# Griffin-style decoder step on Trainium2: attention scores from stacked high and low parts, the recurrent output kept whole until attention, the first recurrent tile from the raw input

## The chip, the cores and the metric

The kernel runs on one core of one Trainium2 chip. The metric is the device time of one execution in microseconds. Three runs of the kernel before took 2084.69, 2086.37 and 2089.06 us. A difference of 0.2% (4.2 us) is about what a measurement of this kernel can tell from no change.

## What is computed

One decoder layer on 1024 prompt tokens and 8 sample tokens (1032 columns), model width 1024, all in fp32:

```python
xn = rmsnorm(x, norm_mix)
lru_x, lru_g, q, k, v = split(xn @ w_in)
hs = rg_lru(causal_conv(lru_x))                  # gates, then h = a * h + u along the tokens
y_lru = (hs * gelu(lru_g)) @ w_branch_lru
q, k = rmsnorm(q), rmsnorm(k)                    # per head of 64
for window, dil in ((128, 1), (512, 4), (2048, 16)):     # 8 heads each
    s = q @ k.T * 64 ** -0.5 + bias              # banded blocks of 128 tokens of one residue mod dil
    o, m, l = softmax(s) @ v
y_att = combine_groups(o, m, l) @ w_branch_att
x = x + (sigmoid(..) * y_lru + sigmoid(..) * y_att) @ w_o
x = x + (silu(gate) * up) @ w_ffn_out
```

## The kernel before

Channels lie on partitions, tokens on columns: a tile is 128 channels by 1032 tokens. A product of a weight matrix is cut into **units**: one unit makes one tile of 128 outputs in one half (slot 0 or 1) of the PSUM tensor `ups`, in three parts of 344 columns. To keep fp32 accuracy at the speed of fp32r, every operand is split into a high part (rounded to fp32r) and a low part (the rest); `unit` (L490) multiplies high by high, high by low and low by high, 72 matmuls of 344 columns in a unit of eight input tiles. SyncE (`weights`, L332) loads the weights of a unit into `wraw`, GpSimd (`split`, L450) makes their two parts in `wsp`, TensorE multiplies, ScalarE and VectorE take the result out.

Each engine has its own list of work, written out by hand, and the engines meet at semaphores. The stages, in order:

- **v**: four value units. The first two (L521, tile by tile as x arrives) and the next two use `big2`, x times the norm gain without the factor 1/rms of each token, which is applied to the result (`values_scaled`, L1229). Before them TensorE makes three lines of the attention bias (`bias_line`, L510), which VectorE takes out (L1213, L1215). At its end `big1` holds the normed x in two parts: `normed` (L1234), `normed_hi` on ScalarE (L908), and the low parts on VectorE (L1237) and, of three tiles, on GpSimd (L461).
- **lru**: 8 iterations of two units, each followed by convolution, gates (L560, small fp32 matmuls), decay and scan. `recur` (L1301) ends with the product of the scan and the gelu branch and splits it into `big2[:, 0]` and `big2[:, 1]` (L1315, L1316).
- **qk**: 12 iterations of two units (j = 0, 1), a query or key tile each. ScalarE copies a unit out and squares it (`evac`, L997), VectorE makes the low part of the squares (`square_low`, L1332), TensorE sums the squares over each head (`stats`, L584, L590), ScalarE takes the root (L1012), VectorE the reciprocal (L1339) and the product (L1341), and the tile is stored to DRAM (`store`, L1008).
- **att0, att1, att2**: one for each head group, four iterations (a pair of heads each). A pair takes its value, query, key and bias tiles from DRAM (`value_load`, `query_loads`, `bias_load`, L379 to L387). TensorE works off the weight units of other products (L627) in 48 pieces, and between them in fixed places (`pair`, L618, `PIECES`) the transposes of V (L641), four chunks of scores (L652), transposes of the probabilities (L664) and products with V (L677). A chunk holds two blocks of 128 queries for each of the two heads. A head's channels are on 64 partitions, so its score is one fp32 matmul with 64 rows of the array, of 128 or 256 key columns; on the chip one fp32 matmul is two instructions. `toks` (L262) picks a block's tokens: neighbouring columns in group 0, every 4th in group 1, every 8th in group 2.
- **ylru, merge, wo, up, down**: the branch products, the output product and the feed-forward part. `ylru` reads `big2` and begins after `lru_done` (L753).

## Time and profile before

| | us |
|---|---|
| median of three runs | 2086.37 (2084.69 to 2089.06) |
| the profiled execution: its own time | 2086.76 |
| its span, first to last instruction | 2085.0 |
| PE busy | 2020.2 (97%) |
| VectorE busy | 907.1 (44%) |
| GpSimd busy | 562.0 (27%) |
| ScalarE busy | 509.4 (24%) |

The span is all that the profile can explain; 1.8 us of the execution's own time lie around it. Busy time is the time in which at least one instruction of the engine runs. Matmuls are pipelined: one lasts 320 ns, but in a stream the next begins about 160 ns later, so durations must not be added up; distances from start to start are used instead. PE is the matmul side of TensorE, PEld its loading of stationary operands.

### The profile page before, as it was taken

Reading aid. Unit: us, or ns where it says so; the run is one execution under the profiler, and the core shown is the slowest. Engines: PE = TensorE matmul, PEld = TensorE weight load, DVE = VectorE, ACT = ScalarE, POOL = GpSimd, SP = SyncE. Lnnn points to the kernel's source line nnn. Section 1 sums busy time; section 2 is a strip of 40 time slices with the busy share of each in tenths; the row PEclk is TensorE's granted clock in tenths of the full one; section 3 lists DMA queues with packets and bytes.
Section 4 is the critical chain, followed back from the end, with each engine's and each line's share of the span. In section 5 each row is a group of like instructions: output and inputs, shape, how many; then the busy total and the mean of one; then the engine's idle time right before and its main releaser. Section 6 shows DMA issues by size and latency. Waiting matters only on the chain.

```text
span 2085.0 us, 32283 instructions
## 1 busy us (share of the span) xinstructions
PE 2020.2 (97%) x12884; PEld 1955.8 (94%) x12884; DVE 907.1 (44%) x913; ACT 509.4 (24%) x725; POOL 562.0 (27%) x330
## 2 busy tenths in 40 slices
PE   7899989999989999999989899999999999999999
PEld 7899988999979999999978899999999999999999
DVE  6666666767763232222256464443220333203331
ACT  4366653333334333233311012201100000000000
POOL 3433322222321111111122133233232332323322
PEclk9999999999999999999999999999999999999999
DMA  5211111222233333424377352111111111111112
GB/s 201 93 35 42 43 42 53 98 83 80 80 126 123 125 106 112 132 101 139 109 267 256 125 196 106 41 51 40 50 41 50 50 40 50 41 50 51 40 57 85
DMA packets 71594, 188.42 MB, mean 90 GB/s; under 512 B 9314, under 2 KB 28797, under 8 KB 70781
## 3 DMA queue, kind: packets, MB, share of 16 engines
q1 hardware_dynamic: 41312, 136.97, 19.3%
q10 hardware_dynamic: 30236, 50.82, 6.7%
q8 instruction: 32, 0.52, 0.1%
q14 instruction: 14, 0.11, 0.0%
HBM read 145.09 MB, written 45.81 MB: 92 GB/s over the span
## 4 chain that ended last, share of the span: by engine, by line
PE 89%; DVE 6%; ACT 1%; issue 1%; DMA 1%; POOL 1%; ACTq 0%; SPq 0%; DVEq 0%; POOLq 0%
PE ups L501 64%; PE ups L627 12%; PE ups L652 3%; PE ups L677 3%; PE aux L664 2%; PE aux L566 1%; PE aux L590 1%; PE ups L521 1%; DVE x L1339 1%; PE aux L641 0%; DVE x L1494 0%; ACT x L1085 0%; DVE ext L1227 0%; POOL big L463 0%; DVE x L1309 0%
## 5 line engine op out<-in xcount | busy, mean ns | idle before, releaser
L501 PE MATMUL ups<-big,wsp 128*128 128x344 f32 x9216 | 1482.4, 322 | 19.2 <-POOL wsp L457 8.5
L501 PEld LDWEIGHTS ups<-big,wsp 128*128 128x128 f32 x9216 | 1462.8, 189 | 35.8 <-issue 16.8
L455 POOL CAST wsp<-wraw 128x1024 fp32r<-128x1024 f32 (+2 forms) x160 | 163.6, 1022 | 1465.9 <-issue 725.2
L457 POOL TENSOR_TENSOR wsp<-wraw,wsp 128x1024 fp32r<-128x1024 f32 (+2 forms) x160 | 382.5, 2391 | 12.8
L627 PE MATMUL ups<-big,wsp 128*128 128x344 f32 x1728 | 291.8, 324 | 0.0
L627 PEld LDWEIGHTS ups<-big,wsp 128*128 128x128 f32 x1728 | 272.7, 189 | 5.3 <-issue 5.2
L1339 DVE RECIPROCAL x<-x 128x1024 f32<-128x1024 f32 x24 | 157.3, 6553 | 75.8 <-ACT x L1015 75.8
L1377 DVE SCALAR_TENSOR_TENSOR x<-ups,ext 128x256 f32<-128x256 f32 (+1 forms) x96 | 48.0, 542 | 235.8 <-PE aux L664 147.2
L1190 ACT ACTIVATE ext<-ext 128x1032 f32<-128x1032 f32 x22 | 23.5, 1068 | 482.5 <-DVE ext L1594 482.4
L1596 DVE TENSOR_TENSOR ext<-ups,ext 128x1032 f32<-128x1032 f32 x22 | 27.1, 1234 | 215.4 <-PE ups L501 215.4
L1610 DVE TENSOR_TENSOR x<-ups,x 128x1032 f32 x24 | 29.6, 1233 | 203.7 <-PE ups L501 203.7
L1085 ACT ACTIVATE x<-x,ext 128x128 f32<-128x128 f32 (+1 forms) x192 | 70.9, 440 | 60.2 <-DVE ext L1385 59.9
L1599 DVE TENSOR_TENSOR ext<-ext 128x1032 f32<-128x1032 f32 x22 | 71.1, 3233 | 4.8 <-DVE ext L1596 4.8
L1594 DVE TENSOR_TENSOR ext<-ups,ext 128x1032 f32<-128x1032 f32 x22 | 27.1, 1234 | 105.4 <-PE ups L501 105.1
L652 PE MATMUL ups<-ext 64*128 64x128 f32 (+1 forms) x384 | 67.1, 476 | 4.7 <-DVEq L1362 4.7
L677 PE MATMUL ups<-x 128*128 128x65 f32 x560 | 67.8, 270 | 0.0
L677 PEld LDWEIGHTS ups<-x 128*128 128x128 f32 x560 | 66.8, 192 | 0.0
L652 PEld LDWEIGHTS ups<-ext 64*128 64x128 f32 x384 | 43.5, 281 | 14.6 <-issue 13.1
L1015 ACT ACTIVATE x<-aux,epst 128x1024 f32<-128x1024 f32 x24 | 26.8, 1117 | 121.2 <-PE aux L590 121.2
L1390 DVE COPY x<-ups 128x260 f32<-128x260 f32 x48 | 20.4, 425 | 81.3 <-PE ups L677 81.3
L1075 ACT ACTIVATE x<-aux 128x768 f32<-128x768 f32 (+1 forms) x32 | 28.6, 892 | 82.9 <-PE ups L677 67.3
L1383 DVE TENSOR_REDUCE x<-x 128x2 f32<-128x256 f32 (+1 forms) x96 | 47.6, 539 | 1.7
(189 smaller groups left out, 1165.4 us busy)
## 6 DMA issues: line engine op xcount, KB each, us to landing
wraw<-w_in SPq DMA_DIRECT2D x52, 512.0 KB, 3.5
wraw<-w_ffn_in SPq DMA_DIRECT2D x44, 512.0 KB, 3.2
out_qkv<-x ACTq DMA_DIRECT2D x28, 512.0 KB, 2.7
ext<-out_qkv SPq DMA_DIRECT2D x24, 512.0 KB, 4.4
x<-x_T SPq DMA_DIRECT2D x16, 516.0 KB, 8.2
x<-gate_s SPq DMA_DIRECT2D x16, 516.0 KB, 4.2
wraw<-w_merge SPq DMA_DIRECT2D x16, 512.0 KB, 5.1
wraw<-w_ffn_out SPq DMA_DIRECT2D x16, 512.0 KB, 3.5
```

What stands on the lines that cost most here:

```text
L455: nc.gpsimd.tensor_copy(hi, raw).then_inc(w_hi, 1)
L457: nc.gpsimd.tensor_tensor(lo, raw, hi.bitcast(F32), ALU.subtract).then_inc(w_split[slot], 1)
L501: ins = nc.tensor.matmul(ups[:, slot, c, 0:CH], wsp[:, slot, w, k, :], src[:, a, k, c * CH:(c + 1) * CH], start=(k == 0 and w + a == 0), s ...
L627: ins = nc.tensor.matmul(ups[:, 0, c, 0:CH], wsp[:, slot, w, k, :], big1[:, a2, k, c * CH:(c + 1) * CH], start=(k == 0 and w + a2 == 0), s ...
L652: ins = nc.tensor.matmul(s_bank[:, hh, 256 * m + 256 - P * nk:256 * m + 256], toks(QT, g, b)[hr], toks(KTT, g, b, nk)[hr], start=True, sto ...
L664: ins = nc.tensor.transpose(pt_bank[:, hh, c:c + P], SB[:, hh, c:c + P], ident[:])
L677: ins = nc.tensor.matmul(o_bank[:, at:at + HD + 1], PTS[:, hh, c:c + P], VTOK[:, b + 1 - nk + k, hh, :], start=(k == 0), stop=(k == nk - 1))
L1085: ins = nc.scalar.activation(SB[:, hh, cols], SB[:, hh, cols], ACT.Exp, bias=NM[:, 2 * m + hh:2 * m + hh + 1])
L1339: step.step(nc.vector.reciprocal(rms_t, rms_t))
L1377: ins = nc.vector.scalar_tensor_tensor(SB[:, :, cols], s_bank[:, :, cols], SCALE, BT[:, :, 0:P * nk][:, :, ::-1], ALU.mult, ALU.add)
L1383: ins = nc.vector.tensor_reduce(OT[:, 2 * n + m, :, HD + 1], SB[:, :, cols], AX_X, ALU.max)
L1599: step.step(nc.vector.tensor_tensor(ext[:, 1, 0:NT], ext[:, 0, 0:NT], ext[:, 1, 0:NT], ALU.mult))
```

## The change

- **Scores.** In the qk stage ScalarE also makes the high part of each normed query or key tile (`QH`) and VectorE the low part (`QL`, `query_low`); SyncE stores them to a new DRAM tensor `hs` (`parts_store`), per head the high part on 64 rows and the low part on the next 64. A pair loads, for each of its two heads, the stacked queries `QS`, the stacked keys `KS`, and the keys stacked the other way round, `KX`. A score is then two fp32r matmuls with all 128 rows: `QS` with `KS` and `QS` with `KX`, which together are all four products of parts.
- **Recurrent output.** `recur` writes the product once, as fp32. It is split later: four tiles in the iterations of att1, four in the last iteration of att2 (`lru_part`, ScalarE the high parts, VectorE the low ones), and `ylru` waits for `ul_done`.
- **First recurrent units.** The two units of lru iteration 0 take `big2`, the raw x, and are multiplied by 1/rms afterwards. TensorE waits for all low parts of `big1` only after them (`nlo_done`). GpSimd no longer helps with low parts and sums.
- **Order.** The bias lines stand between the first value tiles and ScalarE takes them out; the norm gain is loaded by SyncE ahead of x; a dummy activation loads ScalarE's table early; the first `stats` of the qk stage come later; the constants of the decay are computed earlier.

The core of the diff:

```diff
-        QT, KTT, VT = ext[:, 2, 0:SEQ], ext[:, 3, 0:SEQ], tmp(2)[:, 0:SEQ]
+        QH, QL = ([big2[:, 1, 4 + 2 * a + j, 0:SEQ] for j in range(2)] for a in range(2))
+        QS, VT = [ext_r[:, 2 + h, 0:SEQ] for h in range(2)], tmp(2)[:, 0:SEQ]
+        KS, KX = ([big2[:, 1, 2 * a + h, 0:SEQ] for h in range(2)] for a in range(2))
+
+        def lru_part(a, k):
+
+            return big2[:, 0, k, :] if a else big2[:, 1, (k + 4) % KT, :]
...
-                    for n, t in enumerate((QT, KTT)):
-                        sp.dma_start(t, qkv_s[ds(i + (12 * n + 4 * g), 1)].rearrange("a p t -> p (a t)")).then_inc(qk_ld, 16)
+                    for h in range(2):
+                        q, k = (hs[ds(i + (12 * n + 4 * g), 1), h] for n in range(2))
+                        sp.dma_start(QS[h].bitcast(F32), q.rearrange("a p t -> p (a t)")).then_inc(qk_ld, 16)
+                        sp.dma_start(KS[h].bitcast(F32), k.rearrange("a p t -> p (a t)")).then_inc(qk_ld, 16)
+                        for a in range(2):
+                            sp.dma_start(KX[h][a * HD:(a + 1) * HD].bitcast(F32), k[:, (1 - a) * HD:(2 - a) * HD].rearrange("a p t -> p (a t)")).then_inc(qk_ld, 16)
...
+                def parts_store(i, j):
+                    sp.wait_ge(ql_done[j], i + 1)
+                    for h in range(2):
+                        for a, t in enumerate((QH[j], QL[j])):
+                            sp.dma_start(hs[ds(i * 2 + j, 1), h, a * HD:(a + 1) * HD].rearrange("a p t -> p (a t)"),
+                                         t[h * HD:(h + 1) * HD].bitcast(F32)).then_inc(hs_stored[j], 16)
...
+                    for n in range(4):
+                        sp.wait_ge(v_stored[n], 16)
                     for j in range(2):
-                        sp.wait_ge(v_stored[j], 16 * 2)
-                    sp.wait_ge(qn_stored[0], 16 * 8)
+                        parts_store(10, j)
+                    sp.wait_ge(hs_stored[0], 64 * 8)
                     query_loads(0, 0)
                     sp.wait_ge(qsl_done[0], 12)
                     value_load(0, 0)
+                    parts_store(11, 0)
                     sp.wait_ge(bt_fill, 16)
                     sp.wait_ge(st_done[1], 13)
                     bias_load(0, 0)
+                    parts_store(11, 1)
...
+                    if name == "qk":
+                        for j in range(2):
+                            parts_store(i - 2, j)
...
-                                sp.wait_ge(qn_stored[j], 16 * 13)
+                                sp.wait_ge(hs_stored[j], 64 * 13)
...
+                        sp.wait_ge(s_mm, i * 4 + 16 * g)
+                        query_loads(i, g)
                         sp.wait_ge(sa_done, i * 4 + (16 * g + 1))
-                        query_loads(i, g)
...
+                if n == 2:
+                    pe.wait_ge(lines_ld, 48)
+                    bias_line(0)
+                    bias_line(1).then_inc(u_ps, 1)
+                if n == 4:
+                    pe.wait_ge(u_sb, 1)
+                    bias_line(2).then_inc(u_ps, 1)
...
-            def normed_ready(c, k):
-                if c == 0:
-                    wait_low(pe, k)
-
-            unit("lru", 0, 0, big1, ready=normed_ready)
-            unit("lru", 0, 1, big1)
+            unit("lru", 0, 0, big2)
+            unit("lru", 0, 1, big2)
             gates(0, 0)
+            pe.wait_ge(nlo_done, KT)
...
-            qk(0, True)
-            with pe.Fori(1, 12) as i:
-                qk(i, False)
+            for c in range(2):
+                unit("qk", 0, 0, big1, parts=(c,))
+                gates(KT - 1, c + 1)
+            unit("qk", 0, 0, big1, parts=(2,))
+            unit("qk", 0, 1, big1)
+            pe.wait_ge(gate_ev, KT * NCH + 1)
+            unit("qk", 1, 0, big1, parts=(0,))
+            stats(0, 0)
+            unit("qk", 1, 0, big1, parts=(1, 2))
+            unit("qk", 1, 1, big1, parts=(0,))
+            stats(1, 0)
+            unit("qk", 1, 1, big1, parts=(1,))
+            stats(0, 1)
+            unit("qk", 1, 1, big1, parts=(2,))
...
-                                    hr = slice(hh * HD, (hh + 1) * HD)
-                                    ins = nc.tensor.matmul(s_bank[:, hh, 256 * m + 256 - P * nk:256 * m + 256], toks(QT, g, b)[hr],
-                                                           toks(KTT, g, b, nk)[hr], start=True, stop=True)
+                                    for keys in (KS[hh], KX[hh]):
+                                        ins = nc.tensor.matmul(s_bank[:, hh, 256 * m + 256 - P * nk:256 * m + 256], toks(QS[hh], g, b),
+                                                               toks(keys, g, b, nk), start=(keys is KS[hh]), stop=(keys is KX[hh]))
...
-                if k == 2:
-                    act.wait_ge(u_sb, 2)
-                    act.dma_start(u_s.rearrange("(g h) n -> h g n", g=NG), u_lines).then_inc(u_stored, 16)
+                if k == 4:
+                    act.wait_ge(u_ps, 1)
+                    nc.scalar.activation(u_lines[:, 0:2, :], aux[0:HG, :, 0:UL], ACT.Copy).then_inc(u_sb, 1)
+                if k == 6:
+                    act.wait_ge(u_ps, 2)
+                    nc.scalar.activation(u_lines[:, 2, :], aux[0:HG, 0, 0:UL], ACT.Copy).then_inc(u_sb, 1)
+            act.wait_ge(u_sb, 2)
+            act.dma_start(u_s.rearrange("(g h) n -> h g n", g=NG), u_lines).then_inc(u_stored, 16)
...
             def store(i, j):
                 act.wait_ge(qn_done[j], i + 2)
+                act.wait_ge(hs_stored[j], i * 64 + 64)
+                nc.scalar.activation(QH[j], tmp(6 + j)[:, 0:SEQ], ACT.Copy).then_inc(qh_done[j], 1)
                 act.dma_start(qkv_s[ds(i * 2 + j, 1), :, :].rearrange("a p t -> p a t"), tmp(6 + j)[:, 0:SEQ]).then_inc(qn_stored[j], 16)
...
+            act.wait_ge(u_done, KT + 1)
+            evac(0, 0)
+            act.wait_ge(lru_done, KT)
+            act.dma_start(O["lru_out"], sout[:]).then_inc(out_done, 16)
+            act.dma_start(O["state_out"], stc[:]).then_inc(out_done, 16)
+            root(0, 0)
+            evac(0, 1)
+            with act.Fori(1, 12) as i:
+                root(i - 1, 1)
                 evac(i, 0)
-                if not first:
-                    store(i - 1, 0)
+                store(i - 1, 0)
                 root(i, 0)
                 evac(i, 1)
-                if not first:
-                    store(i - 1, 1)
...
+            store(11, 0)
             root(11, 1)
-            store(11, 0)
             store(11, 1)
...
+                        if last and n == 4:
+                            act.wait_ge(s_mm, 48)
+                            for k in range(4, KT):
+                                nc.scalar.activation(lru_part(0, k), big2_f32[:, 0, k, :], ACT.Copy).then_inc(uh_done, 1)
...
+                    if g == 1:
+                        act.wait_ge(lru_done, KT)
+                        for j in range(2):
+                            act.wait_ge(hs_stored[j], 64 * 13)
+                        nc.scalar.activation(big2[:, 1, ds(i + 4, 1), :], big2_f32[:, 0, ds(i, 1), :], ACT.Copy).then_inc(uh_done, 1)
...
+                if last:
+                    square_low(0, 0)
+                step.step(nc.vector.tensor_tensor(big2_f32[:, 0, ds(i, 1), :], H, GE, ALU.mult))
                 dve.sem_inc(z_done, 1)
-                step.step(nc.vector.tensor_copy(big2[:, 0, ds(i, 1), :], U))
-                step.step(nc.vector.tensor_tensor(big2[:, 1, ds(i, 1), :], U, big2[:, 0, ds(i, 1), :].bitcast(F32), ALU.subtract))
                 dve.sem_inc(lru_done, 1)
 
...
+            values_scaled(0)
+            values_scaled(1)
+            dve.wait_ge(u_stored, 16)
+            for k in range(6):
+                normed(k)
+                if k:
+                    normed_low(k - 1)
+            normed_low(5)
+            LX0 = ext[:, 1, :]
+            step.step(nc.vector.memset(LX0[:, 0:3], 0.0))
+            dve.wait_ge(unit_done[0], T0["lru"] + 2)
+            nc.vector.tensor_tensor(chunks(LX0[:, 3:3 + NT]), ups_v[0], chunks(rinv), ALU.mult).then_inc(ps_free[0], 1)
+            normed(6)
+            conv(0, LX0)
+            normed(7)
+            normed_low(6)
+            normed_low(7)
...
+            dve.wait_ge(unit_done[1], T0["lru"] + 2)
+            nc.vector.tensor_tensor(chunks(GE), ups_v[1], chunks(rinv), ALU.mult).then_inc(ps_free[1], 1)
+            values_scaled(2)
+            values_scaled(3)
+            dve.wait_ge(vm_done, 4)
+            dve.wait_ge(ps_free[1], T0["lru"] + 2)
+            nc.vector.memset(ext[:, 0, 0:3], 0.0).then_inc(gx_done, 1)
             with dve.Fori(1, KT) as i:
-                step.loop(i, 14, 1)
+                step.loop(i, 12, 1)
...
+            def query_low(i, j):
+                dve.wait_ge(qh_done[j], i + 1)
+                nc.vector.tensor_tensor(QL[j], tmp(6 + j)[:, 0:SEQ], QH[j].bitcast(F32), ALU.subtract).then_inc(ql_done[j], 1)
...
+            normed_qk(0, 0)
+            square_low(0, 1)
+            normed_qk(0, 1)
+            square_low(1, 0)
+            query_low(0, 0)
+            with dve.Fori(1, 11) as i:
+                step.loop(i, 2, 1)
                 normed_qk(i, 0)
                 square_low(i, 1)
+                query_low(i - 1, 1)
                 normed_qk(i, 1)
                 square_low(i + 1, 0)
-            step.end(11)
-            step.loop(11, 2, 11)
+                query_low(i, 0)
+            step.end(10)
             normed_qk(11, 0)
             square_low(11, 1)
+            query_low(10, 1)
+            query_low(11, 0)
             normed_qk(11, 1)
-            step.end(1)
+            query_low(11, 1)
 
...
+                        if last and n >= 4:
+                            for k in (2 * n - 4, 2 * n - 3):
+                                dve.wait_ge(uh_done, k + 1)
+                                nc.vector.tensor_tensor(lru_part(1, k), big2_f32[:, 0, k, :], lru_part(0, k).bitcast(F32), ALU.subtract).then_inc(ul_done, 1)
+                    if g == 1:
+                        dve.wait_ge(uh_done, i + 1)
+                        own = ds(i, 1)
+                        nc.vector.tensor_tensor(big2[:, 0, own, :], big2_f32[:, 0, own, :], big2[:, 1, ds(i + 4, 1), :].bitcast(F32),
+                                                ALU.subtract).then_inc(ul_done, 1)
```

TensorE, from the last gate matmuls of the lru stage (L566 before, L574 after) to the loop of the qk stage; L590 and L595 are `stats`. Before:

```order
L566 MATMUL aux<-x,bd 128x344 x2
L501 MATMUL ups<-big,wsp 128x344 x72
L590 MATMUL aux<-ext_r,bones_r 128x512 x4
L501 MATMUL ups<-big,wsp 128x344 x24
L611 UNCONDITIONAL_BRANCH
```

and after the change:

```order
L574 MATMUL aux<-x,bd 128x344 x2
L508 MATMUL ups<-big,wsp 128x344 x120
L595 MATMUL aux<-ext_r,bones_r 128x512 x4
L508 MATMUL ups<-big,wsp 128x344 x72
L595 MATMUL aux<-ext_r,bones_r 128x512 x4
L508 MATMUL ups<-big,wsp 128x344 x24
L595 MATMUL aux<-ext_r,bones_r 128x512 x4
```

The first `stats` moved behind 48 more matmuls, and the third stands only 24 matmuls behind the second.

SyncE's queue, from the weights of the first att0 units to the last transfer ahead of the loop. Before (the same pieces, the tensors are `ext` for queries, keys and bias, `x` for values):

```order
L337 DMA wraw<-w_in 128x1024 x2
L384 DMA ext<-out_qkv 128x1024 x2
L380 DMA x<-out_qkv 128x1024
L387 DMA ext<-bt_s 128x2x256
L419 UNCONDITIONAL_BRANCH
```

and after the change (`hs<-big` are stores of parts):

```order
L340 DMA wraw<-w_in 128x1024 x2
L400 DMA hs<-big 64x1024 x8
L388 DMA ext_r<-hs 128x1024
L389 DMA big<-hs 128x1024
L391 DMA big<-hs 64x1024 x2
L383 DMA x<-out_qkv 128x1024
L400 DMA hs<-big 64x1024 x4
L394 DMA ext<-bt_s 128x2x256
L400 DMA hs<-big 64x1024 x4
```

The four loads in rows L388 to L391 come twice, for two heads; the repeated rows are left out. Loads of values and bias now stand behind stores of the last tiles' parts.

## Rows read from the trace of the kernel before

**Rows 1.** Windows of stages: us, each engine's busy us (instructions), PE clock, DMA share, GB/s.

```profile
0.00:97.00 97.00, 79.24 (x440) 73.52 (x441) 70.82 (x63) 39.04 (x44) 41.94 (x24) 0.95 0.43 153
97.00:291.00 194.00, 194.00 (x1157) 184.63 (x1156) 123.89 (x133) 119.03 (x133) 58.94 (x30) 1.00 0.13 43
291.00:344.00 53.00, 40.42 (x224) 39.02 (x223) 33.73 (x20) 21.19 (x23) 10.75 (x6) 0.87 0.13 44
```

**Rows 2.** Timeline, start: start us, us, engine, line, instruction, count, [idle before <-releaser].

```profile
6.91 1.28 ACT L882 ACT_TABLE_LOAD   x1 [6.91 <-DMA x<-x_T]
13.27 3.68 DVE L1218 SCALAR_TENSOR_TENSOR big<-x,gmix,big 128x1032 fp32r<-128x1032 f32 x3
14.69 20.64 PE L521 MATMUL ups<-big,wsp 128*128 128x344 f32 x117 [1.93 <-DVE big L1218]
```

**Rows 3.** Waits of PE (us in total, times, longest), and its timeline at 76 us.

```profile
PE ups L501 <- POOL big L463: 4.6, 2, 2.5
PE ups L501 <- DVE big L1240: 2.6, 2, 1.5
...
76.28 21.54 PE L501 MATMUL ups<-big,wsp 128*128 128x344 f32 x123 [2.13 <-POOL big L463]
```

**Rows 4.** Timelines of PE and ScalarE, lru to qk; a group by line.

```profile
294.34 13.13 PE L501 MATMUL ups<-big,wsp 128*128 128x344 f32 x72 [2.67 <-ACT x L953]
317.40 2.07 PE L590 MATMUL aux<-ext_r,bones_r 128*128 128x512 f32 x4 [9.92 <-DVE ext_r L1334]
...
319.51 1.11 ACT L1015 ACTIVATE x<-aux,epst 128x1024 f32<-128x1024 f32 x1 [3.32 <-PE aux L590]
...
L1339 DVE RECIPROCAL x<-x 128x1024 f32<-128x1024 f32 x21 | 137.6, 6553 | 66.3 <-ACT x L1015 66.3
```

**Rows 5.** PE and VectorE at att0; a window of x's loading; an issue row.

```profile
605.85 1.04 PE L641 MATMUL aux<-ident,x 128*128 128x128 f32 x8
611.59 1.65 PE L652 MATMUL ups<-ext 64*128 64x128 f32 x8 [4.71 <-DVEq L1362]
...
599.76 1.22 DVE L1334 TENSOR_TENSOR ext_r<-x,ext_r 128x1024 fp32r<-128x1024 f32 x1
...
8.00:16.00 8.00, 5.03 (x11) 1.71 (x10) 4.15 (x5) 7.99 (x9) 3.94 (x3) 1.00 1.02 411
...
ext<-out_qkv SPq DMA_DIRECT2D x24, 512.0 KB, 4.4
```

**Rows 6.** PE timelines: weight units and score chunks, groups 0, 1, 2.

```profile
668.46 1.13 PE L652 MATMUL ups<-ext 64*128 64x256 f32 x8
669.53 1.09 PE L664 MATMUL aux<-ident,x 128*128 128x128 f32 x8
...
688.36 0.93 PE L652 MATMUL ups<-ext 64*128 64x128 f32 x8
...
778.47 1.75 PE L652 MATMUL ups<-ext 64*128 64x128 f32 x8
...
1004.88 4.01 PE L627 MATMUL ups<-big,wsp 128*128 128x344 f32 x24
1008.83 1.32 PE L652 MATMUL ups<-ext 64*128 64x128 f32 x8
1010.08 0.66 PE L664 MATMUL aux<-ident,x 128*128 128x128 f32 x4
...
1025.07 1.32 PE L652 MATMUL ups<-ext 64*128 64x128 f32 x8
```

**Rows 7.** Loads: L652, groups 0 and 2; L641, group 2: ns min/median/max.

```profile
L652 PEld LDWEIGHTS ups<-ext x96: 182/186/188, 649.8 to 746.2; 64*128 64x128 f32 x96
...
L652 PEld LDWEIGHTS ups<-ext x128: 308/331/335, 921.4 to 1044.1; 64*128 64x128 f32 x128
...
L641 PEld LDWEIGHTS aux<-ident,x x27: 188/193/197, 920.9 to 1024.8; 128*128 128x128 f32 x27
```

**Rows 8.** PE timeline at the start of ylru.

```profile
1055.79 4.01 PE L501 MATMUL ups<-big,wsp 128*128 128x344 f32 x24 [0.79 <-issue]
```

More of the change, by code:

```diff
@@ L591, in stats, with qk @@
                 ins.then_inc(st_done[j], 1)
[L593 removed]
+            def qk(i):
                 for j in range(2):
[L595 to L605 removed]
+                    unit("qk", i, j, big1, parts=(0, 1))
+                    stats(1 - j, i - 1 + j)
                     unit("qk", i, j, big1, parts=(2,))
```

287 lines of the change are left out of this document (128 added, 159 removed).

## The prediction

> **What bounds the kernel now.** I read the windows of the stages first. TensorE's matmul side is busy in 194.00 of 194.00 us of the lru stage, but only in 79.24 of the first 97 us and in 40.42 of the 53 us from lru to qk, with a granted clock of 0.95 and 0.87 of full speed there [rows 1]. So work of other engines that is taken out of the middle of a stage is worth nothing; only the seams and TensorE's own instructions count. The timeline of the start shows the chain x, VectorE, first matmul [rows 2]. The waits and the timeline at 76 us show the seam between v and lru [rows 3], the timelines of PE and ScalarE and one group of VectorE the seam before qk [rows 4], then comes att0's start [rows 5]. For the scores I read start-to-start distances [rows 6] and the loads of stationary operands [rows 7], and last the start of ylru [rows 8].
>
> The sum is made against the profiled execution's own time, 2086.76, which is 0.4 above the median.
>
> **Start: −2.5.** The first tile of x is there at 6.91, and ScalarE then loads its table for 1.28 us; PE starts at 14.69, 7.8 later [rows 2]. With the change the table is loaded before and the first product needs no work behind it: one more issue of SyncE ahead of x (0.45 estimated, between 0 and the 1.28 that a 512 KB transfer fills), one pass of ScalarE (1.11 [rows 4]), one of VectorE (3.68 / 3 = 1.23 [rows 2]) and hand-overs of 0.15: 6.91 + 2.94 = 9.85, 4.8 us earlier. The later tiles arrive only at x's own rate, and six bias matmuls now stand between value tiles (6 × 0.32 = 1.9), and TensorE, started earlier and stopping more often, stays longer at its low level (+0.4). −4.8 + 1.9 + 0.4 = −2.5; bounds −4.8 and +1.
>
> **v to lru: −9.1.** PE waits 4.6 us for GpSimd's and 2.6 us for VectorE's low parts [rows 3]. The first recurrent units now read the raw x, whose two parts have long been there, so all 7.2 us go. The stretch after the last wait also runs below full speed: 123 matmuls in 21.54 us, where 123 × 0.160 = 19.7 would do (0.160 from 24 matmuls in 4.01 [rows 6]): −1.9, and a further −1.0 for the short pieces between the waits. What is late next: after those 144 matmuls TensorE waits once for all low parts of `big1`, and VectorE now makes the three tiles that GpSimd made, about 3 × 1.23 more. The 144 matmuls cover 23 us; I take +1.0, between 0 and 4. Sum −7.2 − 2.9 + 1.0 = −9.1. The factor 1/rms that is applied behind these units is extra work of VectorE inside the lru stage, which costs nothing while PE is 100% busy there [rows 1], as is the removed split of the recurrent product worth nothing.
>
> **lru to qk: −7.9.** PE waits 2.67 us at 294.34 for ScalarE and 9.92 us at 317.40 for the low part of the squares, and 72 matmuls between take 13.13 us instead of 11.5 [rows 4]. With 48 more matmuls ahead of it (7.7 us), the first `stats` is nearly ready when it comes. But the third stands only 24 matmuls (3.8 us) behind the second, and one chain of VectorE lies between: root 1.11, reciprocal 6.55 [rows 4], product and low part of the squares, 1.22 each [rows 5], 10.1 together, and with hand-overs 10.6. So 6.8 us of wait come back. The stage gets −12.6 (waits) −1.6 −1.0 (clock) +6.8, and the array starts from its low level once more, +0.5: −7.9. Bounds: −14.7 (the new wait is hidden) and −1 (the old wait stays whole behind it). In the loop a tile's VectorE work grows by `query_low`, 1.22; ahead of its reciprocal VectorE idles 66.3 / 21 = 3.16 us [rows 4], so it fits.
>
> **Start of att0: +8.2.** Now PE transposes V at 605.85 and does the first scores at 611.59 [rows 5]. The change puts on SyncE's one queue, ahead of V, 2 MB of parts of the last tiles and 3 MB of queries and keys; behind V another 1 MB and then the bias. The last low part ahead is done about 602.2 (599.76 + 2 × 1.22 [rows 5]). Loading x moved 411 GB/s [rows 5], 1.28 us for 512 KB. 5.5 MB take 14.0 us, so V is there at about 616 instead of before 605.85, the bias 1.25 MB later at 619.2, the scores at 619.5: +7.9, and +0.3 for a slowed clock. Bounds: +2 (parts of tile 10 stored before 602) and +14 (half the rate for the second megabytes).
>
> **Scores: −14.8.** This decides. A chunk is eight instructions before and after. Before, an fp32 score has 64 rows, and the two heads run side by side. In group 0 a chunk takes 669.53 − 668.46 = 1.07 us, and in group 2 1.25 us; group 1's lasts 0.43 longer than group 2's (1.75 against 1.32), hence 1.68 [rows 6]. 24 matmuls of weights ahead of 1008.83 took 3.95 where 3.85 is their pace: entering the 64-row form costs 0.10 [rows 6]. The first chunk of a group 0 pair has two side-by-side steps of 128 columns where the others have 256, and is 0.20 shorter (0.93 against 1.13): 0.10 for 128 columns. Between groups 2 and 1 the same step costs 0.43 / 2 = 0.215. So columns picked with a stride cost about twice what neighbouring ones cost [rows 6].
>
> After: one after the other with 128 rows in fp32r. Neighbouring columns go at 0.160 × 256 / 344 = 0.12 for 256. Group 0: 8 × 0.12 = 0.96, with the entry gone −0.21, times 12 full chunks −2.5. Groups 1 and 2, if fp32r halves the strided cost as it halves the other: 128 columns 0.12, 256 columns 0.23. Group 2: 0.96 against 1.35, −0.39 × 16 = −6.2. Group 1: 4 × 0.12 + 4 × 0.23 = 1.40 against 1.78, −0.38 × 16 = −6.1. Loads must then fit in 0.12. For that speaks the only strided load of 128 rows: V's transposes in group 2, 193 ns a load, near the 186 of neighbouring columns. Against it: the fp32 loads of 64 rows take 331 ns in group 2 and 186 in group 0, 0.145 more [rows 7]. Bounds: −21.8 (0.12 for all) and +20.0 (first rival).
>
> Two rules bear on this. The Trainium skill, TensorEngine Tiling (Array Packing), Key Properties, says that distinct tiles of the array load and multiply in parallel; it speaks against the change, which gives that up. That the trace bears out, since the heads go side by side. The Trainium skill, TensorE: Matmul & The Clock Gate, LDWEIGHTS (loading the stationary operand), lets a load's time depend on its number of columns alone, about 107 ns for 128; by it no stride would ever bind through the loads. The trace disagrees for the fp32 loads, 331 against 186 ns.
>
> **Start of ylru: +3.0.** `ylru` began at 1055.79, right behind the last unit [rows 8]. Now the last four tiles are split in the last iteration of att2: four passes of ScalarE (1.11 each) and four of VectorE (1.22), of which the last end some 3 us behind the last probabilities' work. Bounds 0 and +5.
>
> **Sum.** −2.5 − 9.1 − 7.9 + 8.2 − 14.8 + 3.0 = −23.1: 2086.8 − 23.1 = **2063.7**. The terms' middles can be off by some 9 together: 2054 to 2073 if the likeliest case holds. A difference below 0.2% is about what a measurement can't tell from none.
>
> **Rival 1, slower: strided columns cost the same in fp32r as in fp32 now.** What is slow would then be fetching the column, not multiplying it: 0.23 for 128 columns, 0.445 for 256. Group 2: 8 × 0.23 = 1.84 against 1.35, +0.49 × 16 = +7.8. Group 1: 4 × 0.23 + 4 × 0.445 = 2.70 against 1.78, +0.92 × 16 = +14.7. With group 0's −2.5 it is +20.0, and the sum −8.3 + 20.0: 2098.5. With x us for 128 strided columns the scores give 16 × (20 x − 3.13) − 2.5, so from 0.16 upwards they lose time, and from 0.19 the whole change does. For it: stride already doubles the cost [rows 6], and loads grow too [rows 7]. Chance 0.25.
>
> **Between the two**: only one of the operands is slow, 0.15 to 0.20 for 128 columns: 2074 to 2090, chance 0.14.
>
> **Rival 2: the pair's loads are late.** Each pair now loads 3.25 MB, issued behind its predecessor's last scores: in group 2 at 1010.08 for 1025.07, 15.0 us [rows 6]. A landing takes 4.4 us of which 1.3 is the transfer [rows 5], so 3.41 million bytes have 15.0 − 3.1 = 11.9 us: it decides below 287 GB/s. At 200 GB/s each of ten such loads would be up to 5.2 late, most of it in group 2's three: +16 to +30, 2080 to 2094. Loading x went at 411 [rows 5]. Chance 0.04.
>
> **Rival 3: VectorE's `query_low` delays `stats`.** If it runs ahead of the next low part of squares and the slack there is under 1.22, PE pays up to 1.22 × 22 = 27: 2090. Against it speak 3.16 us of idle in each turn [rows 4]. Chance 0.07.
>
> **The change doesn't do what it says:** the seams keep their waits in another place (the wait for `nlo_done`, the third `stats`), only the scores gain: 2072 to 2080; this lies within the likeliest case's chance of 0.50.
>
> **Numbers.** Likeliest case 0.50. Faster: 0.50, half of the case between, and part of rival 2, 0.60; slower: rival 1, a little of the others, 0.30; same 0.10. The range 2054 to 2100 takes in rival 1's time and the likeliest case's lower end.
>
> **What would show it.** PE's first value matmul at about 9.9; no wait for GpSimd; a wait of about 7 us before the third `stats`; first scores of att0 some 8 us later against the end of the qk stage; a chunk of eight L661 matmuls of 0.96 in groups 0 and 2 and 1.40 in group 1; ylru's first matmul 3 us behind the last unit. Wrong if chunks of group 2 take over 1.4 us, or PE waits for DMA between pairs.

## The result, and the profile after

The changed kernel took 2102.02 us (median of five runs, 2099.93 to 2110.52), against 2086.2 us for the kernel before (five runs, 2084.69 to 2089.06): 1.0081 of it, 95% interval 1.0059 to 1.0104. It is slower by 0.8%, where 2063.7 was forecast. The profiled execution took 2099.93, 13.2 more than the one before.

The loss can be placed, because TensorE does the same 11,196 matmuls of 344 columns in both kernels. Counted from 0, the start of the n-th of them before is set beside the start of the n-th now; where the difference grows, time was lost:

| from | to (n-th matmul) | difference at its end, us | change | forecast |
|---|---|---|---|---|
| start | 0 | -4.2 | -4.2 | |
| first value units | 144 | +0.4 | +4.6 | start in all -2.5 |
| rest of v, first recurrent units | 576 | -8.9 | -9.3 | -9.1 |
| lru | 1584 | -8.9 | 0.0 | 0 |
| last gates, first qk units | 1944 | -15.6 | -6.8 | -7.9 |
| qk | 3168 | -14.8 | +0.9 | 0 |
| start of att0, to the first matmul behind the first scores | 3318 | +0.6 | +15.4 | +8.2 |
| the rest of att0, att1, att2 | 4997 | +16.1 | -1.1, +1.8, +14.7 | scores -14.8 |
| start of ylru | 4998 | +18.2 | +2.1 | +3.0 |
| first units of ylru | 5184 | +13.2 | -4.9 | 0 |
| the rest | 11195 | +13.15 | -0.1 | 0 |

The two seams, from v to lru and from lru to qk, did what they should; att0's start and group 2 ate that up and more. Timeline of TensorE of the changed kernel (start us, us, engine, line, count, what it waited for), at the start, at the two seams, at att0's start and at ylru's:

```profile
10.50 5.50 PE L522 MATMUL ups<-big,wsp 128*128 128x344 f32 x18 [10.50 <-DVE big L1260]
17.37 1.69 PE L522 MATMUL ups<-big,wsp 128*128 128x344 f32 x9 [1.37 <-DVE big L1260]
18.98 1.45 PE L517 MATMUL aux<-big_f 33*8 33x384 f32 x4
...
89.83 4.04 PE L508 MATMUL ups<-big,wsp 128*128 128x344 f32 x24 [1.65 <-DVE big L1301]
...
315.82 1.29 PE L595 MATMUL aux<-ext_r,bones_r 128*128 128x512 f32 x4 [1.89 <-DVE ext_r L1325]
316.91 5.42 PE L508 MATMUL ups<-big,wsp 128*128 128x344 f32 x24
327.36 2.07 PE L595 MATMUL aux<-ext_r,bones_r 128*128 128x512 f32 x4 [5.03 <-DVE ext_r L1325]
...
609.00 1.94 PE L650 MATMUL aux<-ident,x 128*128 128x128 f32 x8 [14.14 <-DMA x<-out_qkv]
611.93 2.07 PE L661 MATMUL ups<-big,ext_r 128*128 128x128 f32 x8 [0.99 <-DMA ext<-bt_s]
...
1073.98 5.60 PE L508 MATMUL ups<-big,wsp 128*128 128x344 f32 x24 [2.86 <-DVE big L1454]
```

The first value matmul comes at 10.50 for 14.69 [rows 2]. GpSimd's wait [rows 3] is gone, and 1.65 us stand in its place. The wait of 9.92 us before the first sum of squares [rows 4] has become 1.89 and 5.03 us before the second and the third, with 24 matmuls between these two, as the order said. V is waited for 14.14 us, where before nothing was waited for at 605.85 [rows 5].

Scores, in groups 1 and 2, and a late pair in group 2:

```profile
778.15 2.10 PE L661 MATMUL ups<-big,ext_r 128*128 128x128 f32 x8
780.08 0.84 PE L673 MATMUL aux<-ident,x 128*128 128x128 f32 x6
...
960.75 2.18 PE L661 MATMUL ups<-big,ext_r 128*128 128x128 f32 x8 [1.41 <-DMA ext<-bt_s]
...
1022.50 2.02 PE L661 MATMUL ups<-big,ext_r 128*128 128x128 f32 x8
1024.35 0.62 PE L673 MATMUL aux<-ident,x 128*128 128x128 f32 x4
```

A chunk takes 1.93 us in group 1 (1.68 before) and 1.85 in group 2 (1.25 before) [rows 6], start to next start. In group 0 the shortest full ones take 0.95, as forecast, but they range up to 1.11. The loads of the scores, in groups 0 and 2 (ns min/median/max):

```profile
L661 PEld LDWEIGHTS ups<-big,ext_r x97: 187/188/309, 649.3 to 765.0; 128*128 128x128 f32 x97
...
L661 PEld LDWEIGHTS ups<-big,ext_r x120: 312/337/347, 922.7 to 1053.5; 128*128 128x128 f32 x120
```

337 against 188 ns: the difference between a strided and a neighbouring load is what it was for 64 rows, 331 against 186 [rows 7], but now eight of them stand one behind the other: 1.85 / 8 = 0.23 us for one. In the old form, two heads side by side, the same stride costs a whole chunk only 0.14 us; an experiment below shows that.

### The profile page after: what moved, and what is told of

Same layout as the page of the kernel before. It is cut to its first block, busy times and chain, and to the rows that moved or that the text cites. A ratio compares the mean times of both kernels' runs of the same rounds, so it can differ in the third digit from the quotient of the medians.

```text
span 2098.1 us, 32772 instructions
## 1 busy us (share of the span) xinstructions
PE 2031.5 (97%) x12884; PEld 1995.4 (95%) x12884; DVE 952.6 (45%) x935; ACT 540.5 (26%) x758; POOL 563.0 (27%) x325
## 4 chain that ended last, share of the span: by engine, by line
PE 85%; DVE 7%; DMA 3%; ACT 2%; issue 2%; SPq 1%; POOL 0%; ACTq 0%; DVEq 0%; POOLq 0%
PE ups L508 63%; PE ups L636 11%; PE ups L661 3%; PE ups L686 2%; DMA o_s<-x 2%; PE aux L673 2%; DVE x L1388 1%; PE aux L574 1%; PE aux L595 1%; PE ups L522 1%; DMA ext<-bt_s 1%; ACT x L1117 0%; DVE ext_r L1325 0%; DVE x L1314 0%; DVE x L1569 0%
## 5 line engine op out<-in xcount | busy, mean ns | idle before, releaser
L483 POOL CAST wsp<-wraw 128x1024 fp32r<-128x1024 f32 (+2 forms) x160 | 175.1, 1094 | 1502.9 <-issue 656.8
L485 POOL TENSOR_TENSOR wsp<-wraw,wsp 128x1024 fp32r<-128x1024 f32 (+2 forms) x160 | 387.5, 2422 | 12.8
L661 PE MATMUL ups<-big,ext_r 128*128 128x128 f32 (+1 forms) x384 | 86.2, 378 | 3.7 <-DMA ext<-bt_s 2.7
L661 PEld LDWEIGHTS ups<-big,ext_r 128*128 128x128 f32 x384 | 80.8, 287 | 4.8 <-DMA ext<-bt_s 3.5
```

Source lines behind the costliest of these rows:

```text
L483: nc.gpsimd.tensor_copy(hi, raw).then_inc(w_hi, 1)
L485: nc.gpsimd.tensor_tensor(lo, raw, hi.bitcast(F32), ALU.subtract).then_inc(w_split[slot], 1)
L661: ins = nc.tensor.matmul(s_bank[:, hh, 256 * m + 256 - P * nk:256 * m + 256], toks(QS[hh], g, b), toks(keys, g, b, nk), start=(keys is KS[ ...
```

## Experiments

### The old scores in the changed kernel

```diff
-        QS, VT = [ext_r[:, 2 + h, 0:SEQ] for h in range(2)], tmp(2)[:, 0:SEQ]
-        KS, KX = ([big2[:, 1, 2 * a + h, 0:SEQ] for h in range(2)] for a in range(2))
+        QT, KTT, VT = ext[:, 2, 0:SEQ], ext[:, 3, 0:SEQ], tmp(2)[:, 0:SEQ]
...
-                    for keys in (KS[hh], KX[hh]):
-                        ins = nc.tensor.matmul(..., toks(QS[hh], g, b), toks(keys, g, b, nk), ...)
+                    hr = slice(hh * HD, (hh + 1) * HD)
+                    ins = nc.tensor.matmul(..., toks(QT, g, b)[hr], toks(KTT, g, b, nk)[hr], start=True, stop=True)
...
-                query_low(i, 0)
...
-                        parts_store(i - 2, j)
```

> The changed kernel with the old scores (fp32, 64 rows, two heads side by side), the old query and key loads, and no parts made or stored; the seams and the late split of the recurrent output stay. Theory A (what was lost lies in the scores, in their loads and in the stores of parts): group 0, 1, 2 chunks are back at 1.07, 1.68, 1.25 us, TensorE's wait for V at att0's start (14.1 us) is gone, the seams keep their 15 us, ylru's start its few: about 2066, 20 us below the kernel before. Rival B (the wait at att0's start is made by the reordered stages, not by the parts): a wait of over 8 us stays at att0's start, and the time is 2075 to 2082.

Measured: 2067.85 us (four runs, 2066.51 to 2072.66), 0.991 of the kernel before (0.9893 to 0.9927). In the timeline V is no longer waited for, and the first scores wait as they did before:

```profile
593.72 1.03 PE L638 MATMUL aux<-ident,x 128*128 128x128 f32 x8
599.47 1.65 PE L649 MATMUL ups<-ext 64*128 64x128 f32 x8 [4.71 <-DVEq L1397]
```

By the count of matmuls, att0's start, att0 and att1 cost nothing more than before, and the 12.1 us gained by the end of qk (this execution's start was slow, see below) are kept to the end of att2. So theory A holds: what was lost lies in the scores, their loads and the stores of parts; the other parts of the change gain 0.9%, some 19 us. This kernel beats both.

The same kernel, run again beside a later experiment:

> The kernel with the old scores once more, beside the one with the bias lines first. Both theories: 2066 to 2070.

Measured: 2068.89 us (2067.17 to 2071.08), 0.991 again (0.9893 to 0.9926).

### The parts made and stored, but not read

The kernel with the old scores, with `QH`, `QL` and their stores to `hs` kept:

```diff
+                            parts_store(i - 2, j)
...
+                query_low(i, 0)
```

> As the kernel with the old scores, but the parts of queries and keys are still made (ScalarE, VectorE) and stored (24 MB), and nobody reads them. Theory A1 (att0's start is late through all the bytes in one queue, stores and loads): the wait for V there is about 8 us, because loads are 1 MB instead of 3 MB but still behind 2 MB of stores: 2072 to 2076. Rival A2 (only the pair's own 3 MB of loads matter): V waits under 3 us, within 2 us of the kernel without parts.

Measured: 2081.05 us (ten runs, 2074.67 to 2086.84), 0.9974 (0.996 to 0.9988).

```profile
599.80 1.94 PE L645 MATMUL aux<-ident,x 128*128 128x128 f32 x8 [7.29 <-DMA x<-out_qkv]
604.49 1.65 PE L656 MATMUL ups<-ext 64*128 64x128 f32 x8 [2.75 <-DMA ext<-bt_s]
```

The wait for V is 7.3 us although the pair loads only 1 MB, close to the 8 of A1 and far from the 3 of A2: the stores, with the queue's wait for the low parts ahead of them, are enough to hold V back. How much is bytes and how much is that wait, this kernel doesn't part. The median is 5 us above its range, and the runs lie 12 us apart; the one profiled (2078.43) shows 8 us of its loss against the kernel without parts at att0's start, and where the slower runs lose the rest was not seen. From here to the change (1 MB of loads against 3, other scores) it is 21 us more.

### Queries from neighbouring columns, keys from neighbouring columns

Two kernels, each with one of the edits:

```diff
-    toks(QS[hh], g, b)
+    toks(QS[hh], 0, b)
...
-    toks(keys, g, b, nk)
+    keys[:, (b + 1 - nk) * P:(b + 1) * P]
```

> The changed kernel with the queries of a chunk (the stationary operand) taken from neighbouring columns in groups 1 and 2 too, so that these groups score other queries. Theory C (a strided load takes about 0.23 us, and nothing hides it): chunks of group 2 fall from 1.85 to about 0.95 us and those of group 1 from 1.92 to 1.4 at most; in all 20 to 25 us less, about 2077. Rival D (fetching strided keys is what takes 0.23 us per 128): the chunks stay as they are.

> The changed kernel with the keys (the moving operand) taken from neighbouring columns in groups 1 and 2 too, queries as they are, so that these groups score other keys. Theory C (the strided load binds): chunks stay at 1.85 and 1.92 us. Rival D: group 2 falls to about 0.95, group 1 to 1.1.

Measured, one execution each: 2095.12 us and 2103.42 us. The chunks, start to next start:

| | group 1 | group 2 |
|---|---|---|
| the change | 1.92 | 1.85 |
| queries from neighbouring columns | 1.39 | 0.87 |
| keys from neighbouring columns | 1.84 | 1.82 |

Theory C holds for the chunks: with the strided stationary operand one load after another takes 0.23 us and sets the pace, whatever the keys do. The loads of the first kernel in group 2:

```profile
L661 PEld LDWEIGHTS ups<-big,ext_r x120: 186/192/224, 923.0 to 1052.4; 128*128 128x128 f32 x120
```

With loads of neighbouring columns group 1 needs 1.39: the 1.40 that the prediction had for it with keys read every 4th column. With 0.11 for the 128 columns that leaves 0.24 us for 256 strided key columns, where 0.12 is the pace of neighbouring ones, as the prediction's halving had it. It shows only once the load no longer binds.

But theory C forecast 2077, and the time is 2095. Sixteen chunks of group 2 gave 15.7 us, yet group 2 as a whole is only 2.9 us shorter than in the changed kernel (group 1 is 6.5 shorter, of 8.5). Its timeline:

```profile
952.18 1.14 PE L661 MATMUL ups<-big,ext_r 128*128 128x128 f32 x8 [0.68 <-DMA ext<-bt_s]
953.14 4.91 PE L636 MATMUL ups<-big,wsp 128*128 128x344 f32 x30
960.21 1.19 PE L661 MATMUL ups<-big,ext_r 128*128 128x128 f32 x8 [2.16 <-DVE x L1436]
962.59 1.11 PE L673 MATMUL aux<-ident,x 128*128 128x128 f32 x4 [1.18 <-ACT x L1117]
963.35 6.10 PE L636 MATMUL ups<-big,wsp 128*128 128x344 f32 x24
```

TensorE now waits at the bias load, and for VectorE and ScalarE, whose work on a pair also starts only with its bias; waits in group 2 are 12.4 us in all instead of 3.1, and 24 weight matmuls take 6.10 us instead of 4.03 behind them, at a granted clock of 0.95 over the stage. So a second limit, the transfers of a pair, lay right under the first. That it is their bytes is tried below in the changed kernel; both edits together were not run.

### The first pair's queries and keys loaded ahead of the stores

```diff
+                    sp.wait_ge(hs_stored[0], 64 * 8)
+                    query_loads(0, 0)
                     for j in range(2):
                         parts_store(10, j)
-                    sp.wait_ge(hs_stored[0], 64 * 8)
-                    query_loads(0, 0)
                     sp.wait_ge(qsl_done[0], 12)
                     value_load(0, 0)
```

> The changed kernel with one edit: SyncE issues the stacked queries and keys of the first pair ahead of the stores of tile 10's parts instead of behind them; everything else, V behind these stores too, stays. Theory E (V is 14 us late because 3 MB of loads, issued only after the last low parts, stand ahead of it in the queue): the wait for V at att0's start falls from 14.1 to 2 to 4 us, the time by 8 to 12, to about 2092. Rival F (what is late is the low part of tile 10, for which the queue waits): the wait stays over 9 us.

Measured: 2098.3 us (2092.49 to 2099.92), 1.006 (1.0043 to 1.0076) of the kernel before.

```profile
603.64 1.94 PE L650 MATMUL aux<-ident,x 128*128 128x128 f32 x8 [5.37 <-DMA x<-out_qkv]
608.71 2.08 PE L661 MATMUL ups<-big,ext_r 128*128 128x128 f32 x8 [3.12 <-DMA ext<-bt_s]
```

The wait for V falls from 14.14 to 5.37 (2 to 4 were forecast, over 9 by rival F), so E holds for two thirds: 3 MB ahead of V in the queue were most of its delay. But the bias, issued behind V and its stores, is waited for 3.12 us instead of 0.99, so both waits together are 6.6 shorter, and the first scores come only 3.2 us earlier, because this execution was 4.6 later at the end of qk. It has a wait of 1.92 us for the low part of squares at 356.3, which the others don't show; VectorE's two steps ahead of it took 2.10 and 3.40 us beside GpSimd. The time of 2092 was forecast and is missed: only the profiled execution came there, and against the changed kernel the gain is not clear of the noise (0.6% slower than the kernel before instead of 0.8%, with overlapping intervals).

### The keys loaded once

```diff
-                        for a in range(2):
-                            sp.dma_start(KX[h][a * HD:(a + 1) * HD]..., k[:, (1 - a) * HD:(2 - a) * HD]...)
...
-                                    for keys in (KS[hh], KX[hh]):
+                                    for a, keys in enumerate((KS[hh], KS[hh])):
```

> The changed kernel without the loads of the swapped keys (1 MB of a pair's 3.25 MB): both matmuls of a score use the keys as stacked, so the scores lack the products of unlike parts and have the like ones twice. Theory G (bytes of a pair's loads make it late in group 2 and at att0's start): TensorE's waits for the bias transfer before and in the second chunk of group 2 pairs (about 7 us in all) are gone, and the wait for V falls from 14.1 by about 4: 2088 to 2092. Rival H (a late issue, not the bytes): waits within 2 us of now, about 2099.

Measured, one execution: 2089.92 us, its start 4.1 us slower than the changed kernel's. That the time still falls into the forecast range is in part luck: the range had no such start in it. V is waited for 9.47 us, 4.7 less; no wait for the bias is left in group 2, and group 2 as a whole is 7.3 us shorter. The waits of TensorE:

```profile
PE aux L648 <- DMA x<-out_qkv: 9.5, 1, 9.5
PE ups L659 <- DMA ext<-bt_s: 3.0, 1, 3.0
```

Theory G holds: the bytes count. The wait of 3.0 us for the bias is that at att0's start. In the changed kernel a pair's loads, issued from 944.67 on, brought the bias at 960.70, 3.41 million bytes in 16.0 us; the window of that time:

```profile
944.00:961.00 17.00, 15.59 (x110) 15.38 (x110) 2.86 (x8) 4.61 (x9) 3.43 (x2) 1.00 0.91 240
```

The 16 DMA engines are busy 0.91 of it and move 240 GB/s, other transfers included, where x was loaded at 411 [rows 5]. At att0's start it was 293 GB/s, with stores among the loads:

```profile
585.00:612.00 27.00, 9.74 (x37) 8.70 (x37) 13.45 (x8) 4.18 (x4) 0.00 (x0) 0.65 0.91 293
```

### Queries from neighbouring columns in the old form

```diff
-    toks(QT, g, b)[hr]
+    toks(QT, 0, b)[hr]
```

> The kernel with the old scores (fp32, two heads side by side), with the queries of a chunk taken from neighbouring columns in groups 1 and 2 too, so that these groups score other queries. Theory K (a strided load binds in this form as well, two heads' loads sharing one path): chunks of group 2 fall from 1.25 to 0.9 us or less, of group 1 from 1.68 to 1.3. Rival L (loads are hidden here, the strided keys cost the time): both stay within 0.1.

Measured, one execution: 2068.12 us; chunks of group 2 1.11 us, of group 1 1.54. Each is 0.14 shorter: more than rival L allows, less than K forecast (0.9 and 1.3). With two heads side by side the strided load costs 0.14 us a chunk, with 128 rows one behind the other 0.53 and 0.98. What keeps the side-by-side form at 1.11 was not looked for. The two forms also differ in the number of rows and in the type (64 rows of fp32, 128 of fp32r); which of the three differences matters was not tried.

### The sums of squares later

The kernel with the old scores:

```diff
-                    unit("qk", i, j, big1, parts=(0, 1))
-                    stats(1 - j, i - 1 + j)
-                    unit("qk", i, j, big1, parts=(2,))
+                    unit("qk", i, j, big1)
+                    stats(1 - j, i - 1 + j)
...
-            unit("qk", 1, 1, big1, parts=(1,))
+            unit("qk", 1, 1, big1, parts=(1, 2))
             stats(0, 1)
-            unit("qk", 1, 1, big1, parts=(2,))
```

> The kernel with the old scores, with each sum of squares behind the third part of a unit instead of the second, 24 matmuls later. Theory I (VectorE's chain of 10.6 us between two sums is what TensorE waits for at the start of qk, 5.0 to 5.5 us, and in the loop it has slack): that wait falls by 3.8, and a part comes back at the last sum before att0: 2 to 4 us less, about 2065. Rival J (the later sum delays the chain by the same time): no change or up to 3.8 more at each seam.

Measured: 2069.23 us (2065.67 to 2073.19), 0.9912 (0.9895 to 0.9928): no difference from the old scores alone. The wait at qk's start is 5.61 us, as long as before, and at att0's start it is 6.48 instead of 2.69:

```profile
592.79 2.08 PE L583 MATMUL aux<-ext_r,bones_r 128*128 128x512 f32 x4 [6.48 <-DVE ext_r L1304]
```

Theory I falls, since the chain itself grew: from the second sum to the third 14.4 us pass, where 11.5 passed in the kernel with the old scores. VectorE and GpSimd in that stretch, VectorE first:

```profile
321.49 6.55 DVE L1367 RECIPROCAL x<-x 128x1024 f32<-128x1024 f32 x1 [2.43 <-ACT x L1028]
328.08 2.06 DVE L1369 SCALAR_TENSOR_TENSOR x<-x,gqk 128x1024 f32<-128x1024 f32 x1
330.06 3.36 DVE L1304 TENSOR_TENSOR ext_r<-x,ext_r 128x1024 fp32r<-128x1024 f32 x1
...
328.02 1.04 POOL L471 CAST wsp<-wraw 128x1024 fp32r<-128x1024 f32 x1 [10.04 <-issue]
329.13 3.20 POOL L473 TENSOR_TENSOR wsp<-wraw,wsp 128x1024 fp32r<-128x1024 f32 x1
```

The product and the low part take 2.06 and 3.36 us while GpSimd makes the parts of a weight tile; in the kernel with the old scores GpSimd does that at 334.20 in the second run of it, and they take 1.28 and 1.22. By the order of the program TensorE ends a unit before the sum instead of after it, so the weights' place is free earlier, GpSimd starts earlier, and both meet. The same is seen in the changed kernel ahead of its second sum: GpSimd from 310.33 on, VectorE's two steps 2.03 and 3.39, and a wait of 1.89 that the prediction did not have. The changed kernel's trace from 300 to 600 us shows which of GpSimd's two passes it is: the 17 of VectorE's passes over 1024 columns with two input tensors that overlap the second one (L485, which reads two tensors) take 2.03 to 3.42 us, the ten that overlap only the first one (L483, a cast) take 1.22 to 1.29 like all others.

### The bias lines first again

The kernel with the old scores:

```diff
+            pe.wait_ge(lines_ld, 48)
+            bias_line(0)
+            bias_line(1).then_inc(u_ps, 1)
+            pe.wait_ge(u_sb, 1)
+            bias_line(2).then_inc(u_ps, 1)
...
-                if n == 2:
-                    bias_line(0); bias_line(1)
-                if n == 4:
-                    bias_line(2)
```

VectorE takes them out, as in the kernel before.

> The kernel with the old scores, with the bias lines where the kernel before has them: all three ahead of the first value tile, taken out by VectorE. Theory M (bias lines between value tiles, and the halts between the first tiles, cost the start its gain: 2.2 us of matmuls and, in some executions, a granted clock of 0.66 to 0.89 between 15 and 30 us): the first value matmul comes about 1 us later, at 12, but the 144th ends by 40 us and the clock between 15 and 30 us is 1.00; 2 to 3 us less than with the old scores alone, about 2065, and the runs lie closer together. Rival N (the clock there is chance, the lines are hidden): the 144th matmul at 41 to 45 as before, the time within 1 us of the other.

Measured: 2064.73 us (2063.46 to 2069.85), 0.9893 (0.9875 to 0.991); the kernel with the old scores alone on the same chip 2068.89 (2067.17 to 2071.08). TensorE's start:

```profile
5.55 2.72 PE L505 MATMUL aux<-big_f 33*8 33x384 f32 x4 [5.55 <-DMA big_f<-c_one]
9.31 1.45 PE L505 MATMUL aux<-big_f 33*8 33x384 f32 x2 [1.04 <-DVE big_f L1232]
12.69 2.92 PE L516 MATMUL ups<-big,wsp 128*128 128x344 f32 x9 [1.93 <-DVE big L1238]
15.94 1.90 PE L516 MATMUL ups<-big,wsp 128*128 128x344 f32 x9 [0.33 <-DVE big L1238]
18.41 11.89 PE L516 MATMUL ups<-big,wsp 128*128 128x344 f32 x74 [0.57 <-DVE big L1238]
```

The first value matmul comes 2 us later than in the kernel beside it, the 144th (from 0) at 39.1 instead of 40.9. So the start went as theory M says: the lines between the tiles cost more than the early start gave. The whole time is 4.2 us lower, more than the 2 to 3 forecast, but the two intervals overlap (0.9875 to 0.991 and 0.9893 to 0.9926), so the gain is likely and not certain. It is the lowest median of this study, 22.7 us below the kernel before. That its runs would lie closer together is not shown (6.4 against 3.9 us).

What the start can cost in the other order is seen in the kernel whose keys were loaded once, in the window from 15 to 30 us:

```profile
15.00:30.00 15.00, 13.15 (x48) 10.49 (x49) 13.00 (x13) 7.06 (x8) 0.00 (x0) 0.66 0.36 127
```

The granted clock is 0.66 there, so most of the window ran at the lower of the two levels. Of ten profiled kernels with the lines between the tiles five show less than 1.00 in this window (0.66 to 0.89), and their 144th matmul comes at 42.0 to 44.9 us; in the other five it is at 40.0 to 40.9. The kernel before and the one with the lines first have 1.00. In the ten TensorE had done 18 value matmuls and then waited for the third tile: 1.79 to 2.33 us in the five with the lower clock, 1.06 to 1.64 in the other five.

## Why the prediction was wrong, point by point

A gain of 23.1 us was forecast, a loss of 13.2 came in the profiled execution. Two terms make nearly all of the 36 us between them: the scores (forecast -14.8, measured +15.5) and the start of att0 (+8.2, +15.4).

- **Start, forecast -2.5, measured +0.4.** The first matmul came at 10.50, 0.6 later than worked out, and 4.6 us were given back. 2.1 of them are the lines (1.9 forecast). The first 18 matmuls took 5.50 us, but they were slow in the kernel before too, 4.91, so that is 0.6, near the 0.4 taken. The step that failed is the wait for the third tile, 1.37 us, which the sum put at nothing ("The later tiles arrive only at x's own rate"). It was not x that was late; the low part of the third tile stood behind a pass of VectorE that took 3.42 us instead of 1.23, beside GpSimd:

```profile
11.64 3.26 POOL L485 TENSOR_TENSOR wsp<-wraw,wsp 128x1024 fp32r<-128x1024 f32 x1
12.57 3.42 DVE L1264 TENSOR_TENSOR big_f<-big_f 128x1032 f32<-128x1032 f32 x1
16.02 1.29 DVE L1260 SCALAR_TENSOR_TENSOR big<-x,gmix,big 128x1032 fp32r<-128x1032 f32 x1
```

  In other executions of this order the start cost up to 4.3 more.
- **v to lru, forecast -9.1, measured -9.3.** Right by its own steps: the 7.2 us of waits went, the pace came back, and the new wait for the low parts is 1.65, where +1.0 was taken.
- **lru to qk, forecast -7.9, measured -6.8.** Right: a wait of 5.03 before the third sum, forecast 6.8, and one of 1.89 before the second, which was not: VectorE's two short steps took 5.4 us there instead of 2.5, beside GpSimd. The order of the instructions showed the 24 matmuls between two sums, and the durations did the rest.
- **Start of att0, forecast +8.2, measured +15.4.** The mechanism was right (V behind stores and 3 MB of loads), and so was the time at which the queue can go on: the last low part ahead of it is done at about 588.2, 14.0 before the 602.2 that were worked out in the old kernel's time, while TensorE comes 14.7 earlier. What failed is the size of the transfers' term. V is there at 609.0, 21 us behind that low part, where 14.0 were taken for 5.5 MB, and only four of the eight stores, 1 MB, were still to come:

```profile
586.99 2.36 DVE L1395 TENSOR_TENSOR big<-x,big 128x1024 fp32r<-128x1024 f32 x2
588.24 3.04 SPq L400 DMA_DIRECT2D hs<-big  x4
591.32 1.16 SPq L388 DMA_DIRECT2D ext_r<-hs  x1
597.33 0.60 SPq L383 DMA_DIRECT2D x<-out_qkv  x1
```

  The rate was taken from loading x, 411 GB/s; there all transfers together moved 293, and the 4.5 MB that were still to come up to V had only part of that: 4.7 million bytes in 20.8 us, 227 GB/s. The bound of +14 did not hold.
- **Scores, forecast -14.8, measured +15.5 (-1.1, +1.8, +14.7 by group, where -2.5, -6.1 and -6.2 were forecast).** Here the forecast failed. The step is "speaks for that the only strided load of 128 rows: V's transposes in group 2, 193 ns a load": the fp32 loads of 64 rows, 331 against 186, were the row to go by. They were listed as what spoke against. Rival 1 named 0.23 us for 128 strided columns, and that is what was measured, but it put it on the keys and so expected 2.70 us a chunk in group 1, where 1.92 came: it is the load alone, and 128 or 256 keys behind it make little difference. The loads cost group 2 16 × (1.85 - 1.35) = 8.0 us, with the 0.10 of the old entry counted; the other 7 us in group 2 are late transfers and the clock behind them, and 7.3 us go when the keys are loaded once.
- **Rival 2 (the pair's loads are late)** was given 0.04, with 287 GB/s as the point where it decides. By its own sum, 3.41 million bytes in 16.0 - 3.1 us, it was 264. It happened beside rival 1, and the run with neighbouring queries shows that without rival 1 it would have taken its place: 2095. That two limits lie on each other is what the sum could not show, as it priced the pair's gap with the scores as long as before; shorter scores shorten the gap.
- **Rival 3** (`query_low` delays the sums) did not come as priced: qk as a whole lost 0.9 us. The kernels without the parts lose nothing there, so this belongs to the parts; in one execution it was 4.6, with the wait at 356.3. **ylru +3.0**: measured +2.1.
- **Not foreseen:** 4.9 us less between ylru's start and matmul 5184. It comes with the old scores too, so it belongs to the rest of the change. The traces show the place, in the kernel before and in the changed one:

```profile
1087.79 1.93 PE L710 MATMUL aux<-big_f,x 128*32 128x512 f32 x8 [4.55 <-DVE ext L1433]
...
1102.45 1.06 PE L719 MATMUL aux<-big_f,x 128*32 128x512 f32 x8 [0.28 <-DVE ext L1508]
```

  VectorE's pass that TensorE waits for took 2.12 us before and takes 0.69 now, and it began 29.8 us behind ylru's start before and begins 27.7 behind it now. What in the change did that was not tried, and stays open.

The rule of the Trainium skill, TensorEngine Tiling (Array Packing), Key Properties, that tiles of the array load and multiply in parallel, did bear on the time: in groups 1 and 2 the old form, with two heads side by side, was faster (1.68 and 1.25 us a chunk against 1.92 and 1.85), though it multiplies in fp32; with neighbouring queries it was not (1.11 against 0.87 in group 2). That the parallel loads alone make this difference is not shown. The rule of the Trainium skill, TensorE: Matmul & The Clock Gate, LDWEIGHTS (loading the stationary operand), that the time depends on the number of columns alone, holds for neighbouring columns (0.11 us a load at 0.87 / 8) and not for strided ones (0.23).

## What to carry to other kernels

When an operand gets more rows and loses its neighbour on the array, look at how its stationary side is addressed: a load of every 4th or 8th column of the queries took twice as long as one of neighbouring columns, and it set the pace of short matmuls. Price a transfer by the rate at which the queue ran with the same mixture of loads and stores, and against the gap that faster engines will leave it, not against the old one. And take a change apart before it is judged: this one was 0.8% slower, and without its scores 0.9% faster.

## What the hardware showed that was not expected

- The strided load takes 0.15 us more in both forms (337 against 188 ns with 128 rows, 331 against 186 with 64). Side by side it costs a chunk of group 2 0.14 us, one behind the other 0.98.
- V's transposes in group 2 load 128 rows of every 8th column in 193 ns, at 0.12 us each, and show nothing of it. The rows (`aux<-ident,x`) don't tell which of the two tensors is the one loaded; by the program it is V. The difference from the scores was not tried.
- An early start can be a slow one: the first 18 matmuls, begun at 10.5 us, took 5.5 us (4.9 when begun at 14.7), and in five of the ten executions with this order the clock was below its full level again between 15 and 30 us.
- VectorE's passes over 1024 columns with two tensors take 1.28 and 1.22 us alone, and up to 2.06 and 3.42 beside GpSimd's subtraction of two tensors; beside its cast they stay at 1.22 to 1.29.
- The transfers of a pair moved 240 GB/s with the DMA engines busy 0.91 of the time, where x's rows came at 411.
